# Gates of seven output blocks computed together, with seven products instead of eight on 12 of 32 contraction tiles

## The diff under test

The up-projections of all eight blocks are computed first, and their results are kept in SBUF; block 0's two gates are computed ahead of them as before. The gates of blocks 1 to 7 follow, both gates of a block in one pass over the 32 contraction tiles. A unit of work is now a contraction tile of both gates: ScalarE rounds 128x1024 at a time, VectorE writes the rest over the raw tile, TensorE does twelve matmuls. Twelve of the 32 tiles are taken in six pairs (quads): token tiles x contraction tiles on one side and contraction tiles x gates on the other make a 2x2 by 2x2 block product, done with seven products, 21 matmuls where eight products would be 24. Their sums of weight tiles (T1 to T4) are made by VectorE for every pair and block; the sums of h (E, F, G) are made once, beside the up-projections. Seven PSUM banks accumulate a block, and eight VectorE operations (drain) put the four gate results together at its end, from four accumulators copied out by ScalarE before and one product bank. The loops over the merge blocks are written out. Before, one DMA brought two contraction tiles of one gate; now one brings one contraction tile of both gates, into a ring of six.

The diff, cut to its core (left out: the placing of buffers and semaphores, the sums of h, the side work of block 0, renamed counters, the shifted ring in the output projection):

```diff
--- before
+++ after
-N_GATE = 2 * KT + 2 * UT
-N_MERGE = N_AT + NB * N_GATE
+N_UP = N_AT + 2 * KT
+N_UB = N_UP + NB * UT
+N_OUT = N_UB + NB * UT
...
+QUADS = 6
+SPAN = 5
+LEAD = 2
+PAIR = [LEAD + SPAN * p + 3 for p in range(QUADS)]
+UNITS = LEAD + QUADS * 7
+BLOCKS = NB - 1
...
+RAWS = 6
+HIS = 4
+S_HI, S_B11, S_T41, S_T23 = 3, 4, 5, 6
+T4, T1, T2, T3 = 0, 1, 2, 3
+DRAINS = 8
...
+MIX_X = {6: 0, 8: 1, 10: 2, 12: 3}
+MIX_SUM = {14: 0, 38: 1, 40: 2, 42: 3}
+MIX_HI = {44: 0, 45: 1, 46: 2, 47: 3}
+MIX_LO = {50: 0, 52: 1, 54: 2, 56: 3}
...
+        his = [w_hi[:, 0:2, :], w_hi[:, 2:4, :], hx2[:, :, :], hx3[:, :, :]]
...
+        c11, c21, c12, c22 = lev[:, 0:BLK], lev[:, BLK:2 * BLK], mis[:, :], outp[:, :]
+        b_p1, b_q6, b_p5, b_p7 = acc[:, 0, 0:BLK], acc[:, 0, BLK:2 * BLK], acc[:, 1, 0:BLK], acc[:, 1, BLK:2 * BLK]
...
+            load_steps(count(N_AT), w_in_r, C_GA, KT)
+            load_steps(count(N_AT + KT), w_in_r, C_GB, KT)
             with sp.Fori(0, NB) as j:
-                load_steps(count(N_AT, N_GATE, j), w_in_r, j * BLK + C_GA, KT)
-                load_steps(count(N_AT + KT, N_GATE, j), w_in_r, j * BLK + C_GB, KT)
-                load_steps(count(N_AT + 2 * KT, N_GATE, j), w_ua_r, j * BLK, UT)
-                load_steps(count(N_AT + 2 * KT + UT, N_GATE, j), w_uh_r, j * BLK, UT)
+                load_steps(count(N_UP, UT, j), w_ua_r, j * BLK, UT)
+            with sp.Fori(0, NB) as j:
+                load_steps(count(N_UB, UT, j), w_uh_r, j * BLK, UT)
+            def wait_spent(q):
+                b, k = q // KT, q % KT
+                sp.wait_ge(unit_done, spent(b, k))
+                if is_pair(k):
+                    sp.wait_ge(t_summed, 4 * (b * QUADS + (k - LEAD) // SPAN + 1))
+            gates = w_in_r[:, :, C_GA:C_GA + 2 * D].rearrange("p c (two n) -> p c two n", two=2)
+            for j in range(1, NB):
+                for k in range(KT):
+                    q = (j - 1) * KT + k
+                    r = q % RAWS
+                    if q >= RAWS:
+                        wait_spent(q - RAWS)
+                    elif q < RING:
+                        sp.wait_ge(lo_ready, N_OUT - 2 * RING + 2 * q + 2)
+                    else:
+                        sp.wait_ge(pe_done, N_OUT - RING + 2 * (q - RING) + 2)
+                    sp.dma_start(raw_g[:, r, :, :], gates[:, k, :, j * BLK:(j + 1) * BLK]).then_inc(g_landed[r], 16)
...
-            def merge(n, j, side):
-                before = [(staged, 3 * GROUPS + 1), (silu_done, 2 * GROUPS)] if side else [(ya_done, j), (yb_part, j)]
+            def first_gates(n):
+                before = [(staged, 3 * GROUPS + 1), (silu_done, 2 * GROUPS)]
                 for k in range(2 * KT):
                     step_r(n, k, k // KT, h_hi, h_lo, k % KT, k % KT == KT - 1, before[k // KT])
-                    if side:
-                        attn_side(k % 16, lambda i, u=k // 16: (GROUPS - 1) * GH + u + i, GROUPS - 1)
-                        if k < 48:
-                            attn_scores(k % 16, lambda i, u=k // 16: (GROUPS - 1) * GH + u + 1 + i, GROUPS - 1)
-                if side:
-                    pe.wait_ge(a_lo_done, HEADS)
-                    pe.wait_ge(b_lo_done, HEADS)
+                    attn_side(k % 16, lambda i, u=k // 16: (GROUPS - 1) * GH + u + i, GROUPS - 1)
+                    if k < 48:
+                        attn_scores(k % 16, lambda i, u=k // 16: (GROUPS - 1) * GH + u + 1 + i, GROUPS - 1)
+            def ups(n, v, w_h, w_l, free):
                 for k in range(UT):
-                    step_r(n, 2 * KT + k, 0, a_hi, a_lo, k, k == UT - 1, (sig_a_done, j + 1))
-                for k in range(UT):
-                    step_r(n, 2 * KT + UT + k, 1, b_hi, b_lo, k, k == UT - 1, (sig_b_done, j + 1))
-            merge(count(N_AT), 0, True)
-            with hinted(pe, NB) as j:
-                merge(count(N_AT, N_GATE, j), j, False)
+                    step_r(n, k, v % 2, w_h, w_l, k, k == UT - 1, free)
+            first_gates(count(N_AT))
+            for j in range(NB):
+                free = [(sig_a_done, 1), (sig_b_done, 1), (ya_done, 1)][j] if j < 3 else (up_copied, j - 2)
+                ups(count(N_UP + j * UT), j, a_hi, a_lo, free)
+            for j in range(NB):
+                free = (up_copied, NB - 2 + j) if j < 2 else (yb_part, 1) if j == 2 else (up_copied, NB - 1 + j - 2)
+                ups(count(N_UB + j * UT), j, b_hi, b_lo, free)
+            def plain(b, k):
+                u, r = plain_unit(b, k), (b * KT + k) % RAWS
+                if k == 0 and b:
+                    pe.wait_ge(c_copied, 4 * b)
+                ends = k == KT - 3
+                meet = [(c11, 0, slice(0, P), False), (c12, 1, slice(0, P), False), (c22, 1, slice(P, SEQ), ends), (c21, 0, slice(P, SEQ), False)]
+                pe.wait_ge(g_hi_ready, u + 1)
+                for o, half, tok, _ in meet:
+                    nc.tensor.matmul(o, h_hi[:, k, tok], his[u % HIS][:, half, :], start=k == 0, stop=False)
+                    nc.tensor.matmul(o, h_lo[:, k, tok], his[u % HIS][:, half, :], start=False, stop=False)
+                pe.wait_ge(g_lo_ready, u + 1)
+                for o, half, tok, stop in meet:
+                    m = nc.tensor.matmul(o, h_hi[:, k, tok], lo_g[:, r, half, :], start=False, stop=stop)
+                m.then_inc(unit_done, 1)
+            def products(u, meet, start, stop):
+                pe.wait_ge(g_hi_ready, u + 1)
+                for o, (l_hi, l_lo), half, _, fresh in meet:
+                    nc.tensor.matmul(o, l_hi, his[u % HIS][:, half, :], start=start and fresh, stop=False)
+                    nc.tensor.matmul(o, l_lo, his[u % HIS][:, half, :], start=False, stop=False)
+                pe.wait_ge(g_lo_ready, u + 1)
+                for o, (l_hi, l_lo), half, w, fresh in meet:
+                    m = nc.tensor.matmul(o, l_hi, w, start=False, stop=stop)
+                m.then_inc(unit_done, 1)
+            def quad(b, p):
+                k = PAIR[p]
+                r1, r2 = (b * KT + k) % RAWS, (b * KT + k + 1) % RAWS
+                start, stop = p == 0, p == QUADS - 1
+                if p == 0 and b == 0:
+                    pe.wait_ge(up_copied, 2 * BLOCKS)
+                    pe.wait_ge(mix_lo_done, 4)
+                if p == 0 and b:
+                    pe.wait_ge(drained, DRAINS * b)
+                a11 = (h_hi[:, k, 0:P], h_lo[:, k, 0:P])
+                a12 = (h_hi[:, k + 1, 0:P], h_lo[:, k + 1, 0:P])
+                a22 = (h_hi[:, k + 1, P:SEQ], h_lo[:, k + 1, P:SEQ])
+                d = (h_hi[:, k, P:SEQ], h_lo[:, k, P:SEQ])
+                e, f, g = ((hi[:, p, :], lo[:, p, :]) for hi, lo in ((e_hi, e_lo), (f_hi, f_lo), (g_hi, g_lo)))
+                products(quad_unit(b, p, S_HI), [(c11, a12, 0, lo_g[:, r2, 0, :], False), (c12, g, 1, lo_g[:, r2, 1, :], False)], start, stop)
+                products(quad_unit(b, p, S_B11), [(b_p1, a11, 0, lo_g[:, r1, 0, :], True)], start, stop)
+                products(quad_unit(b, p, S_T41), [(c21, a22, 0, tlo[:, T4, :], False), (b_p5, d, 1, tlo[:, T1, :], True)], start, stop)
+                products(quad_unit(b, p, S_T23), [(b_q6, e, 0, tlo[:, T2, :], True), (b_p7, f, 1, tlo[:, T3, :], True)], start, stop)
+            for b in range(BLOCKS):
+                for k in range(LEAD):
+                    plain(b, k)
+                for p in range(QUADS):
+                    for i in range(3):
+                        plain(b, LEAD + SPAN * p + i)
+                    quad(b, p)
...
+            project(count(N_OUT), [(c_copied, 4 * BLOCKS), (drained, DRAINS * BLOCKS)], True)
...
-            def y_copy(j):
-                act.wait_ge(y_turned, j + 1)
-                nc.scalar.activation(flat(j), flat(NB - 1), ACT.Copy).then_inc(y_ready, 1)
...
+            def free_hi(u):
+                if u == 0:
+                    act.wait_ge(pe_done, N_OUT - 2)
+                elif u < HIS:
+                    act.wait_ge(pe_done, N_OUT)
+                else:
+                    act.wait_ge(unit_done, u - HIS + 1)
+            def round_plain(b, k):
+                q, u = b * KT + k, plain_unit(b, k)
+                act.wait_ge(g_landed[q % RAWS], (q // RAWS + 1) * 16)
+                free_hi(u)
+                nc.scalar.activation(his[u % HIS], raw_g[:, q % RAWS, :, :], ACT.Copy).then_inc(g_hi_ready, 1)
+            def round_quad(b, p, i):
+                u, q = quad_unit(b, p, i), b * KT + PAIR[p]
+                if i == S_HI:
+                    act.wait_ge(g_landed[(q + 1) % RAWS], ((q + 1) // RAWS + 1) * 16)
+                    src, to = raw_g[:, (q + 1) % RAWS, :, :], his[u % HIS]
+                elif i == S_B11:
+                    act.wait_ge(g_landed[q % RAWS], (q // RAWS + 1) * 16)
+                    src, to = raw_g[:, q % RAWS, 0, :], his[u % HIS][:, 0, :]
+                else:
+                    if i == S_T41:
+                        act.wait_ge(t_summed, 4 * (b * QUADS + p + 1))
```

(237 more changed lines are left out.)

219 lines of the change are left out of this document (161 added, 58 removed).

## The program it belongs to

```python
# SEQ = 256, D_MODEL = 4096, everything float32
h = rmsnorm(x, norm_gain[l])
proj = jnp.einsum('bsd,dn->bsn', h, w_in[l])
qa, ka, va, za, qb, fb, ib, zb, ga, gb = jnp.split(proj, SPLIT_POINTS, axis=-1)
a = window_sink_attention(qa, ka, va, attn_sinks[l]) * jax.nn.silu(za)   # 256 x 2048
...                                                                       # b: 256 x 2048
y = (jax.nn.sigmoid(ga) * jnp.einsum('bsc,cd->bsd', a, w_up_attn[l])
     + jax.nn.sigmoid(gb) * jnp.einsum('bsc,cd->bsd', b, w_up_hgrn[l]))
x = x + jnp.einsum('bsd,de->bse', y, w_out[l])
return rmsnorm(x, final_norm_gain)
```

## Baseline

| what | value |
|---|---|
| time, median of 3 runs | 2618.65 us (2618.43 to 2618.88) |
| profiled execution, span | 2616.0 us |
| TensorE matmul busy | 2604.2 us (100%) |
| VectorE busy | 1798.7 us (69%) |
| ScalarE busy | 1445.0 us (55%) |
| mean granted TensorE clock | 0.998 of full speed |
| DMA | 503.38 MB, mean 192 GB/s |
| chain that ended last | PE 99% |

### Its profile

How to read it: one execution, slowest core, us unless ns; L and a number is a source line. 1 busy time by engine, 2 the same in 40 slices (tenths; PEclk the granted TensorE clock), 3 DMA queues, 4 the chain that set the end, 5 groups by cost and what they waited for, 6 DMA issues and landing times.

```text
span 2616.0 us, 38939 instructions
## 1 busy us (share of the span) xinstructions
PE 2604.2 (100%) x12073; PEld 2157.8 (82%) x12073; DVE 1798.7 (69%) x3848; ACT 1445.0 (55%) x2421; POOL 0.2 (0%) x4
## 2 busy tenths in 40 slices
PE   9999999999999999999999999999999999999998
PEld 8888888888888888888888888888888888888886
DVE  6676897887888778878765656565656565755555
ACT  6556666666675655555544444444444444544544
POOL 0000000000000000000000000000000000000000
PEclk9999999999999999999999999999999999999999
DMA  7666666666666666666666666666666666666666
GB/s 253 193 193 183 180 182 188 186 181 186 178 188 180 185 185 178 182 178 177 186 194 195 191 194 192 195 191 194 192 195 192 193 192 193 197 220 210 212 211 205
DMA packets 258935, 503.38 MB, mean 192 GB/s; under 512 B 15552, under 2 KB 15760, under 8 KB 258832
## 3 DMA queue, kind: packets, MB, share of 16 engines
q1 hardware_dynamic: 258608, 502.02, 64.2%
q10 hardware_dynamic: 224, 0.03, 0.0%
HBM read 497.80 MB, written 4.19 MB: 192 GB/s over the span
## 4 chain that ended last, share of the span: by engine, by line
PE 99%; DVE 0%; DMA 0%; ACT 0%; SPq 0%; ACTq 0%; issue 0%
PE acc L458 32%; PE acc L459 32%; PE acc L462 32%; PE lev L479 0%; DMA x_in<-in_x_dram 0%; PE outp L473 0%; PE lev L508 0%; PE lev L485 0%; PE outp L516 0%; DVE w_lo L979 0%; PE acc L651 0%; PE acc L648 0%; PE acc L647 0%; PE outp L493 0%; PE outp L518 0%; PE outp L517 0%
## 5 line engine op out<-in xcount | busy, mean ns | idle before, releaser
L979 DVE TENSOR_TENSOR w_lo<-raw,w_hi 128x512 fp32r<-128x512 f32 x1824 | 1250.9, 690 | 744.3 <-ACT w_hi L672 734.1
L672 ACT ACTIVATE w_hi<-raw 128x512 fp32r<-128x512 f32 x1824 | 1142.8, 631 | 1091.5 <-PE acc L462 1078.9
L458 PE MATMUL acc<-w_hi,h_hi 128*128 128x512 f32 x3184 | 1249.5, 392 | 0.2 <-ACT w_hi L672 0.2
L459 PE MATMUL acc<-w_hi,h_lo 128*128 128x512 f32 x3184 | 1240.5, 390 | 0.0
L462 PE MATMUL acc<-w_lo,h_hi 128*128 128x512 f32 x3184 | 981.7, 390 | 0.2
L462 PEld LDWEIGHTS acc<-w_lo,h_hi 128*128 128x128 f32 x3184 | 597.8, 188 | 126.4 <-DVE w_lo L979 1.2
L458 PEld LDWEIGHTS acc<-w_hi,h_hi 128*128 128x128 f32 x3184 | 598.2, 188 | 121.8 <-issue 0.5
L459 PEld LDWEIGHTS acc<-w_hi,h_lo 128*128 128x128 f32 x3184 | 598.4, 188 | 120.2
L458 PE MATMUL acc<-w_hi,a_hi 128*128 128x512 f32 x256 | 99.7, 390 | 0.0
L458 PE MATMUL acc<-w_hi,b_hi 128*128 128x512 f32 x256 | 99.7, 389 | 0.0
L459 PE MATMUL acc<-w_hi,a_lo 128*128 128x512 f32 x256 | 99.7, 389 | 0.0
(11 more groups left out here) (191 smaller groups left out, 1096.4 us busy)
## 6 DMA issues: line engine op xcount, KB each, us to landing
raw<-in_w_in_dram SPq DMA_DIRECT2D x672, 512.0 KB, 3.8
raw<-in_w_out_dram SPq DMA_DIRECT2D x128, 512.0 KB, 3.9
raw<-in_w_up_attn_dram SPq DMA_DIRECT2D x64, 512.0 KB, 3.6
raw<-in_w_up_hgrn_dram SPq DMA_DIRECT2D x64, 512.0 KB, 3.6
xr<-in_x_dram SPq DMA_DIRECT2D x8, 512.0 KB, 4.4
out_dram<-xr SPq DMA_DIRECT2D x6, 512.0 KB, 3.6
x_in<-in_x_dram SPq DMA_DIRECT2D x2, 1024.0 KB, 10.0
fgain<-in_final_norm_gain_dram SPq DMA_DIRECT2D x8, 256.0 KB, 5.7
```

Source lines behind the costliest of these rows:

```text
L458: nc.tensor.matmul(o, l_hi[:, kt, tok], w_hi[:, s, :], start=kt == 0, stop=False)
L459: nc.tensor.matmul(o, l_lo[:, kt, tok], w_hi[:, s, :], start=False, stop=False)
L672: nc.scalar.activation(w_hi[:, k % RING, :], raw[:, (k // 2) % RING, k % 2, :], ACT.Copy).then_inc(hi_ready, 1)
L979: nc.vector.tensor_tensor(w_lo[:, k % RING, :], raw[:, (k // 2) % RING, k % 2, :], w_hi[:, k % RING, :].bitcast(F32), ALU.subtract).then_i ...
```

## Measured

Run time went down by 0.71%.

The kernel took 2599.72 us (median of 4 runs, 2599.24 to 2600.02) against 2618.54 us before, a ratio of 0.9929 with a 95% interval of 0.9915 to 0.9943. That is 18.8 us less, where 126 removed matmuls are worth 28.6 us.

What follows compares the result with a forecast made beforehand. TensorE was taken to bound the merge: 28.6 us gained from 126 matmuls, less about 1 us at each of seven block ends and 2 us for the last block's late drains, about 20 us net, so 2598 us, between 2589 and 2617.

Steps and rivals of the forecast that it cites:

- The price of a matmul: TensorE in the merge: 0.227 us a matmul, from six in 1.36 us; 126 removed matmuls give 28.6 us.
- Between blocks: Block ends: TensorE waits for four accumulators copied out between two 1.04 us roundings, about 1 us at each of seven.
- The last block and the first output block: End of the gate blocks: about 1 us at the last block's end and 2 us for its late drains.
- VectorE's load: VectorE per gate block: 83.6 us by full durations, estimated 75 us with 0.09 off each of 95 operations.
- the prediction's strongest way to a slower kernel: Gate blocks: VectorE fails to overlap, cycle 83.6 plus some 5 us, over 87.0; kernel about 2628 us; slower: chance 0.11.

## Afterwards

### Why the prediction was right, and which of its terms were not

**The main cause.** TensorE bounds the kernel, and the change takes 126 of its 512-column matmuls away, three in each of 42 quads. With three matmuls a quad put back and everything else of the change kept, the kernel took 2622.3 us, against 2599.7 us with them gone and about 2618 us before. So the saved matmuls are the whole gain. The rest of the change (up-projections first, one pass over both gates, wider operations, more VectorE work) costs about 4 us by itself, nearly all of it in the first output block, which took 49.1 us in that run and 44.4 in the kernel before.

**The price of a matmul held.** The prediction took 0.227 us each from the 1.36 us of a six-matmul step, 28.6 us in all. A block with 384 matmuls and no waits took 87.04 us, which is 0.2267 us each. The Trainium skill, "TensorE: Matmul & The Clock Gate", section "Back-to-back issue gap", has 518 cycles, about 216 ns, as the gap of an isolated matmul of 512 columns at 2.4 GHz. The stream in this trace differs, at 226.7 ns with fp32r operands and a granted clock of 1.00, and the measurement decides. An estimate by that figure would be 126 x 0.216 = 27.2 us.

**Between blocks: the mechanism held, the size was too large.** The prediction said that TensorE would wait about 1 us at each of seven block ends for accumulators that ScalarE copies out between two roundings. The trace shows this wait, but at 0.5 us: at one end the fourth copy was done at 1731.13 us and the next matmul, due at 1730.79, began at 1731.18. The gate blocks in the middle take 83.5 us against 82.97 us of matmuls. Six such ends cost some 3 us, not 6. The term counts all four copies. The kernel does wait for all four, but a block's first six matmuls write only accumulators that were copied out earlier. Waiting for each accumulator on its own would by these times take the wait away, an argument that no run tested. With three more matmuls between the start of the copying and the block's end the wait was gone, as the fourth copy was then done 0.3 us before it was needed. A wait of 0.7 us in the first gate block was in no term: TensorE needs VectorE's first w_lo there, and VectorE had been idle for 5.1 us, until ScalarE had copied out the last up-projection.

**The last block and the first output block: the place held, the size was too small.** The prediction allowed about 1 us for the last gate block and 2 us for its late drains, 3 us in all. They cost 2.1 us and, beyond what the first output block had of waits before the change, 5.0 us: 7.1 us. The last gate block has, beside its own work and the previous block's y, four of the 128x1024 subtractions that split y for the output projection. Then in the first output block eight drains, three products, sixteen transposes and four more of those wide subtractions stand between the 32 narrow ones, of which TensorE needs one every 1.36 us; where two transposes lie in a step VectorE takes 1.62 us, and a wide subtraction beside them puts it back by over 1.1 us. With the drains, products and transposes left out the kernel took 2593.8 us, and the first output block 44.3 instead of 49.5 us. With the sums of weight tiles cut to 32 columns the last gate block took 1.9 us less, the first output block 0.9 less and the middle ones the same.

**VectorE's load: under-estimated, without harm in the middle blocks.** The prediction estimated 75 us a block, from 83.6 us of durations less 0.09 us for each of 95 operations, as it had seen one operation start 0.09 us before the end of the one in front. The block showed 79.3 us busy. The durations are 83.2 us in the trace, so their size was right; but only 45 of the 95 operations overlap the one in front, which takes off 3.7 us and not 8.6. Nearly all transposes and those that follow them do not overlap, nor does an operation that waits for the one before it, as the chained sums do, nor one before which VectorE was idle:

```profile
1851.73 0.69 DVE L1739 TENSOR_TENSOR tsum<-tsum,raw_g 128x512 f32<-128x512 f32 x1
1852.45 0.69 DVE L1742 TENSOR_TENSOR tsum<-tsum,raw_g 128x512 f32<-128x512 f32 x1
1853.25 1.23 DVE L1759 TENSOR_TENSOR lo_g<-raw_g,hx 128x1024 fp32r<-128x1024 f32 x1
```

Here the next start comes after 0.72 and 0.80 us, where operations of this size that wait for nothing follow by 0.60 us. The measured load still fits under 83 us, which is why the middle blocks kept TensorE's pace. How narrowly, was measured: 7.2 us more of VectorE work a block made the block 87.14 us and the kernel 2622.5 us. So the prediction's strongest way to a slower kernel, a VectorE cycle longer than the 87.0 us that a block's gates took before, was about 7 us of VectorE work a block away. The Trainium skill, "Perfetto Trace Analysis", section "Identifying the Most-Contended Engine", says that occupancy is a fair measure for VectorE of how near it is to its limit. The traces agree: 79.3 of 83.5 us busy is 95%, and 9% more work was over the limit.

**How the sum came out.** The matmuls bring 28.6 us. The waits take 1.2 in the first gate block, 2.7 in the next five, 2.1 in the last and 5.0 in the output projection, 11 us together where about 9 were forecast; 1.0 us is gained at the two ends of the kernel, from a cause that is not shown and may be the difference between two runs. That 2598 us came so near to 2599.7 is in part luck: the block ends were set 3 us too high, the last block and what follows it 4 us too low, and 0.7 us was in no term.

### What to carry to other kernels

Where TensorE is busy without a gap, a Strassen step (seven block products in place of eight, paid for with sums) is worth at most the matmuls it removes, here 0.227 us each; here 18.8 of 28.6 us were left. VectorE, which pays for it in sums and drains, has to stay under the shortened block time; compare those two numbers block by block, not over the whole span. Count the side work of the last block against the stage that follows it: in the middle blocks it was free, and at the change of stage the same drains, products and transposes cost 5 us. Where accumulators have to be copied out before the next block can use them, let each matmul wait for its own accumulator and not for all of them, and look what stands before the last copy in its engine's queue, here a full-width rounding; both are read from the trace and the code, and neither was tried.

### What the runs showed of the hardware

A two-input VectorE operation on fp32 that waits for nothing starts 0.08 to 0.09 us before the end of the one in front (0.60 us after a 0.69 us operation, 1.13 after 1.22); with a semaphore from the operation in front it starts 0.03 to 0.11 us after its end. A 32x256 transpose took 0.44 us, and what follows one starts 0.01 us after its end. The durations in a steady gate block were 0.68 to 0.69 us for 512 columns and 1.22 to 1.23 for 1024. The Trainium skill, "VectorE: DVE Perf Modes", section "The TRN2 errata", has (N + 151) / 0.96 ns for an fp32 tensor_tensor; the traces agree, with 690.6 ns worked out for 512 columns against 680 to 695 in the sums of weight tiles, and 1224 ns for 1024 against 1216 to 1226 in the rests of those sums. After a wait TensorE does not return to its pace at once: the second matmul starts 0.34 us after the first (1731.18 to 1731.52), and only then do they follow by 0.23.
